# A one-hot expansion on TensorE: two fp32r matmuls on a split gate in place of one fp32 matmul, one-hots built four tokens at a time

## The chip, the cores and the metric

The kernel runs on one core of a Trainium2 chip. The metric is the device time of one execution in microseconds (us), as a median of several runs; lower is better. The engines are TensorE (PE in the profile, with its weight loads shown as PEld), VectorE (DVE), ScalarE (ACT), GpSimd (POOL) and SyncE (SP), which only issues transfers here.

## The reference, cut to what matters

The program is a two-layer trunk over 512 tokens with a model width of 1024: a mixer, a PEER feed-forward and a gated embedding in each layer. The change lies in the PEER part, which both layers run:

```python
def peer(h, w_q, sub_k1, sub_k2, u, v):
    ...
    top_s, pos = lax.top_k(cand_s, PEER_TOPK)            # 16 of 256 for each of 8 heads
    idx = jnp.take_along_axis(cand_i, pos, axis=-1)      # i1 * 128 + i2: one of 16384 experts
    gate = jax.nn.softmax(top_s.astype(F32), axis=-1)
    ...
        act = jax.nn.gelu(jnp.einsum('tkd,td->tk', u[ix], hx), approximate=False) * gx
        return jnp.einsum('tk,tkd->td', act, v[ix])
```

The kernel gathers nothing. It computes gelu(u h) for all 16384 experts, multiplies by a gate that is zero for every expert a token did not choose, and multiplies the result by all of v. The dense gate of one token is a 128 by 128 matrix: the sum over its 128 choices s of gate[s] at row i2[s], column i1[s].

## The kernel before, in words

Every large product is made of fp32r matmuls. A "unit" is one weight tile of 128 by 1024 that SyncE loads into `w_raw`. ScalarE copies it to `w_hi`, which rounds it to fp32r (`split_hi`, L142), VectorE subtracts to get `w_lo` (`split_lo`, L149), and TensorE multiplies it in 24 matmuls of 128x512: 8 tiles times hi·hi, hi·lo and lo·hi (`product`, L156). `w_raw` has 4 slots, `w_hi` and `w_lo` have 2.

The PEER part of a layer runs as four blocks, one behind the other, with a barrier of all engines between them: `peer_topk`, `peer_decode`, `peer_gates` and `peer_values`. All but the last work through units of u, 128 in all; `ACT gelu` (L847) takes each unit's result from PSUM. `peer_decode` finishes with the table `selected`: for each choice s (a partition) and each token, the first key, the second key and the gate. TensorE turns three 128x512 arrays into PSUM (L1074), and VectorE copies them out (L1121).

`peer_gates` (L1129) works through 96 units, and between them makes the dense gates of the 512 tokens, four tokens ("a four") at a time. For each token:

- VectorE builds `first_hot` (L1182), 128x128, with partition s holding gate[s] at column i1[s] and 0 elsewhere;
- GpSimd builds `second_hot` (L1211), with partition s holding 1 at column i2[s];
- TensorE multiplies them (L1231), in fp32; the 4 results of a four fill one PSUM bank, and two banks alternate;
- ScalarE copies the bank into `gate_group` (L1250), from where GpSimd stores it 32 tokens at a time (L1192).

Both one-hot rings hold 16 tokens, so both builders may be four fours ahead of TensorE. The loop has 8 rounds of 12 units; a round has 16 fours, spread by `fours(k)` behind units k = 0 to 9: one four behind units 0, 2, 5 and 7, two behind units 1, 3, 4, 6, 8 and 9, none behind units 10 and 11. Each engine's order within unit k is written by hand:

- TensorE: product of unit k, then the fours of k.
- ScalarE: `w_hi` of unit k + 1 (once unit k - 1 has been multiplied), gelu of unit k and its store, then the copies of the fours of k.
- VectorE: `w_lo` of unit k + 1, then the builds of the fours of k.
- GpSimd: only builds and stores, one four after another.

The semaphores are `hot_first` (h1), `hot_second` (h2), `gate_summed` (gm, matmuls done) and `gate_copied` (gc, bank free).

Of the kernel before, what the change touches and what calls it, by code (L numbers as in the profile page):

```python
# [18 lines left out]
F32 = mybir.dt.float32  # L19
# [6 lines left out]
P = 128  # L26
T = 512
# [1001 lines left out]
def peer_decode(p, b, rows, us, n0, nxt):  # L1029


    nc = p.nc
    names = ("gate_shifted", "gate_exp", "dec_ready", "dec_turned")
    gs, ge, dr, dt = (p.sig(n) for n in names)
    S = PEER_HEADS * SEL
    NS = TT * S
    N, u0 = 12, p.unit
    with ExitStack() as ctx:  # L1038
# [4 lines left out]
        gsum = p.sb("gate_sum", [P, TT * PEER_HEADS], ctx=ctx)  # L1043
        gx = p.sb("gate_terms", [P, NS], ctx=ctx)
        block = ctx.enter_context(nc.Block())

# [32 lines left out]
        def _(dve):  # L1079
# [40 lines left out]
            v.memset(b["sel"][:, :, T:], 0.0)  # L1120
            link(v.tensor_copy(b["sel"][:, :, 0:T], p.ps[:, 2:5, :]))  # L1121
            link.done()
            assert next(los, None) is None
    for s in (gs, ge, dr, dt):
        s.base += 1
# [3 lines left out]
def peer_gates(p, b, rows, us, n0, gates, nxt):  # L1129
# [5 lines left out]
    names = ("hot_first", "hot_second", "gate_summed", "gate_copied", "gate_stored0", "gate_stored1",  # L1135
             "gate_keys", "gate_zeroed")
    h1, h2, gm, gc, gd0, gd1, gk, gz = (p.sig(n) for n in names)
    gd = (gd0, gd1)
# [13 lines left out]
    with ExitStack() as ctx:  # L1152
        o1 = p.sb("first_hot", [P, R, KEYS], ctx=ctx)
        o2 = p.sb("second_hot", [P, R, KEYS], ctx=ctx)
        held = p.sb("wait_holder", [P, Q], ctx=ctx)
        kb = p.sb("token_keys", [P, 2, 3, TG], ctx=ctx)
        gb = p.sb("gate_group", [P, 2, KEYS, TG], ctx=ctx)
# [4 lines left out]
        def _(dve):  # L1162
            v = nc.vector
            v.tensor_copy(kb[:, 0, :, :], sel[:, :, 0:TG]).then_inc(gk.sem, 1)
            with dve.Fori(0, NS) as g:
                for k in range(UN):
                    p.split_lo(dve, g * UN + u0 + k + 1, (u0 + k + 1) % RAW)
                    for q in fours(k):
# [8 lines left out]
                        if q % 8 == 0:  # L1177
                            dve.wait_ge(gk.sem, g * 2 + gk.base + q // 8 + 1)
                        dve.wait_ge(gm.sem, g * TS + gm.base + 4 * q + 4)
                        for t in range(4 * q, 4 * q + 4):  # L1180
                            c = kb[:, t // TG, :, t % TG:t % TG + 1]
                            ins = v.tensor_scalar(o1[:, t % R, :], p.iota[:, :], c[:, 0, :], c[:, 2, :],  # L1182
                                                  ALU.is_equal, ALU.mult)
                        ins.then_inc(h1.sem, 4)

# [34 lines left out]
        @block.tensor  # L1220
        def _(pe):
            pe.sem_inc(gm.sem, R)
            with pe.Fori(0, NS) as g:
                for k in range(UN):
                    rows.multiply(pe, g * UN + n0 + k, (n0 + k) % 2, g * UN + u0 + k, (u0 + k) % RAW)
                    for q in fours(k):
                        pe.wait_ge(h1.sem, g * TS + h1.base + 4 * q + 4)
                        pe.wait_ge(h2.sem, g * TS + h2.base + H0 + 4 * q + 4)
                        pe.wait_ge(gc.sem, g * Q + gc.base + q + 1)
                        for r in range(4):  # L1230
                            ins = nc.tensor.matmul(p.ps[:, 2 + q % 2, r * KEYS:(r + 1) * KEYS],  # L1231
                                                   o2[:, (4 * q + r) % R, :], o1[:, (4 * q + r) % R, :],
                                                   start=True, stop=True)
                        ins.then_inc(gm.sem, 4)
# [21 lines left out]
        def _(sp):  # L1256
# [7 lines left out]
            p.unit -= NS * UN  # L1264
    h1.base += T
    h2.base += T + H0
    gm.base += T + R
# [552 lines left out]
def ffn(p, layer, nxt):  # L1820
# [4 lines left out]
    with ExitStack() as outer:  # L1825
        b = {"sel": p.sb("selected", [P, 3, T + TG], ctx=outer)}
        rows = Rows(p, d["acts"], p.sb("gelu", [P, 2, T], ctx=outer))
# [141 lines left out]
```

## Time and profile before

| | |
|---|---|
| median of 3 runs | 5001.21 us (4999.61 to 5001.91) |
| span of the profiled execution | 4997.8 us |
| TensorE, matmuls busy | 4569.2 us, 91% of the span |
| VectorE busy | 2514.1 us, 50% |
| ScalarE busy | 1829.0 us, 37% |
| GpSimd busy | 848.8 us, 17% |

The span runs from the first to the last instruction of one profiled execution; the time of that same execution outside the profiler isn't given, so the median of the runs stands in for it: it is 3.4 us above the span. Busy time counts the instructions of an engine; matmuls are pipelined and each one's end is modelled, so consecutive matmuls overlap in the records, and the distance between their starts, not their duration, is what one costs. The two runs of `peer_gates` lie at about 1041 to 1695 us and 3522 to 4176 us of the span.

### The profile page before, as it was taken

To read this page: it belongs to the slowest core of one execution; us is meant where nothing else is said; L and a number is where in the kernel's file an instruction comes from. 1 tells how busy PE (TensorE), PEld (TensorE's weight loads), DVE (VectorE), ACT (ScalarE), POOL (GpSimd) and SP (SyncE) were. 2 spreads that over 40 slices of the span, in tenths; PEclk is the share of its full clock that TensorE was granted. 3 is DMA by queue.
4 is the path that set the end of the run, shared out by engine and by line. 5 is a ranking of instruction groups with operands and counts; after the bars stand their busy time and mean duration, and the time that the engine had idled before them with its cause. 6 is when DMAs were issued, how large, how long until landed. Compare 5 with 4: busy or idle time off the path is not lost. (4 is left out here: it accounts for less than half of the span.)

```text
span 4997.8 us, 64109 instructions
## 1 busy us (share of the span) xinstructions
PE 4569.2 (91%) x20773; PEld 3674.5 (74%) x20773; DVE 2514.1 (50%) x5390; ACT 1829.0 (37%) x2430; POOL 848.8 (17%) x1435
## 2 busy tenths in 40 slices
PE   7877789989999899999869898899999998999997
PEld 5744467778888688888657776677788886888885
DVE  3453439854344444444466566498444434444444
ACT  2223223334444333333345355333344443333323
POOL 0001000055555200000000000000655651000000
PEclk9958999999999999999989999999999999999998
DMA  2200022344454655554211221233444446555531
GB/s 98 72 0 0 21 84 101 113 157 170 167 181 167 222 198 197 192 184 148 72 51 64 71 67 55 84 103 116 170 168 170 164 170 225 189 197 197 197 130 63
DMA packets 176896, 649.26 MB, mean 130 GB/s; under 512 B 16944, under 2 KB 17072, under 8 KB 171696
## 3 DMA queue, kind: packets, MB, share of 16 engines
q1 hardware_dynamic: 100944, 371.41, 22.0%
q0 software_dynamic: 39008, 209.72, 12.1%
q10 hardware_dynamic: 36864, 67.13, 3.5%
q8 instruction: 42, 0.69, 0.1%
q14 instruction: 38, 0.31, 0.0%
HBM read 503.48 MB, written 144.70 MB: 130 GB/s over the span
## 5 line engine op out<-in xcount | busy, mean ns | idle before, releaser
L166 PE MATMUL ps<-h_hi,w_hi 128*128 128x512 f32 x4296 | 1713.8, 399 | 152.4 <-PEq L233 52.2
L152 DVE TENSOR_TENSOR w_lo<-w_raw,w_hi 128x1024 fp32r<-128x1024 f32 x694 | 863.5, 1244 | 1709.3 <-ACT w_hi L146 1706.9
L166 PE MATMUL ps<-h_hi,w_lo 128*128 128x512 f32 x4296 | 1688.2, 393 | 0.0
L166 PE MATMUL ps<-h_lo,w_hi 128*128 128x512 f32 x4296 | 1685.6, 392 | 0.0
L166 PEld LDWEIGHTS ps<-h_hi,w_hi 128*128 128x128 f32 x4296 | 816.2, 190 | 334.1 <-issue 114.7
L146 ACT ACTIVATE w_hi<-w_raw 128x1024 fp32r<-128x1024 f32 x694 | 736.8, 1062 | 856.0 <-PE ps L166 755.9
L166 PEld LDWEIGHTS ps<-h_hi,w_lo 128*128 128x128 f32 x4296 | 813.7, 189 | 175.2
L166 PEld LDWEIGHTS ps<-h_lo,w_hi 128*128 128x128 f32 x4296 | 816.0, 190 | 163.1
L1211 POOL TENSOR_SCALAR second_hot<-iota,token_keys 128x128 f32<-128x128 f32 x1024 | 676.1, 676 | 0.0
L166 PE MATMUL ps<-y_hi,w_hi 128*128 128x512 f32 x1216 | 478.3, 393 | 54.4 <-DVE y_lo L1350 48.3
L166 PE MATMUL ps<-y_lo,w_hi 128*128 128x512 f32 x1216 | 476.8, 392 | 0.0
L166 PE MATMUL ps<-y_hi,w_lo 128*128 128x512 f32 x1216 | 476.5, 392 | 0.0
L847 ACT ACTIVATE gelu<-ps 128x512 f32<-128x512 f32 x256 | 153.1, 598 | 761.2 <-PE ps L166 760.9
L1250 ACT ACTIVATE gate_group<-ps 128x512 f32<-128x512 f32 x256 | 270.1, 1136 | 110.5 <-PE ps L1231 98.6
L166 PEld LDWEIGHTS ps<-y_hi,w_hi 128*128 128x128 f32 x1216 | 230.5, 190 | 107.4 <-issue 49.5
L1189 POOL MEMSET gate_group<- 128x8192 f32 x2 | 13.9, 6935 | 1711.5 <-POOLq L1038 1711.5
L1182 DVE TENSOR_SCALAR first_hot<-iota,token_keys 128x128 f32<-128x128 f32 x1024 | 286.4, 349 | 0.0
L1231 PEld LDWEIGHTS ps<-first_hot,second_hot 128*128 128x128 f32 x2048 | 251.1, 192 | 31.5 <-issue 22.8
L1231 PE MATMUL ps<-first_hot,second_hot 128*128 128x128 f32 x2048 | 262.8, 279 | 7.7 <-POOL second_hot L1211 7.5
L166 PEld LDWEIGHTS ps<-y_hi,w_lo 128*128 128x128 f32 x1216 | 230.6, 190 | 48.4
L166 PEld LDWEIGHTS ps<-y_lo,w_hi 128*128 128x128 f32 x1216 | 230.7, 190 | 47.3
L1326 POOL DMA_DIRECT2D gelu_block<-acts x30 | 26.5, 885 | 1125.3 <-DVE h_lo L1350 576.1
(270 smaller groups left out, 3324.9 us busy)
## 6 DMA issues: line engine op xcount, KB each, us to landing
w_raw<-in_u SPq DMA_DIRECT2D x256, 512.0 KB, 3.5
w_raw<-in_v SPq DMA_DIRECT2D x256, 512.0 KB, 3.5
gates<-gate_group POOLq DMA_DIRECT2D x36, 2048.0 KB, 7.8
acts<-gelu ACTq DMA_DIRECT2D x256, 256.0 KB, 2.1
gate_block<-gates POOLq DMA_DIRECT2D x32, 2048.0 KB, 18.1
gelu_block<-acts POOLq DMA_DIRECT2D x30, 2048.0 KB, 11.8
w_raw<-in_od_in SPq DMA_DIRECT2D x65, 512.0 KB, 3.5
w_raw<-in_ev_in SPq DMA_DIRECT2D x33, 512.0 KB, 3.4
```

Of the source, the lines that this page charges most:

```text
L146: self.nc.scalar.activation(self.wh[:, slot % SPL, :], self.raw[:, slot, :], ACT.Copy).then_inc(self.sig("w_hi_ready").sem, 1)
L152: self.nc.vector.tensor_tensor(self.wl[:, slot % SPL, :], self.raw[:, slot, :], self.wh[:, slot % SPL, :].bitcast(F32), ALU.subtract).then ...
L166: ins = self.nc.tensor.matmul(out, a[:, s, w], b[:, k, :], start=first and j == 0 and m == 0, stop=last and j == n - 1 and m == 2)
L847: p.nc.scalar.activation(self.ga[:, s, :], p.ps[:, s, :], ACT.Gelu).then_inc(self.ge.sem, 1)
L1182: ins = v.tensor_scalar(o1[:, t % R, :], p.iota[:, :], c[:, 0, :], c[:, 2, :], ALU.is_equal, ALU.mult)
L1189: nc.gpsimd.memset(gb[:, :, :, :], 0.0).then_inc(gz.sem, 1)
L1211: ins = nc.gpsimd.tensor_scalar(o2[:, t % R, :], p.iota[:, :], kb[:, t // TG, 1, t % TG:t % TG + 1], None, ALU.is_equal)
L1231: ins = nc.tensor.matmul(p.ps[:, 2 + q % 2, r * KEYS:(r + 1) * KEYS], o2[:, (4 * q + r) % R, :], o1[:, (4 * q + r) % R, :], start=True, st ...
L1250: nc.scalar.activation(gb[:, half, :, at:at + 4].rearrange("p a t -> p t a"), p.ps[:, 2 + q % 2, :].rearrange("p (t a) -> p t a", t=4), AC ...
L1326: pool.dma_start(at[:, 1 - s, :, :], rows[:, bass.ds(i * B + B, B), :]).then_inc(bl[1 - s].sem, 16)
```

## The change

The gate of each choice is split at the end of `peer_decode` into a part rounded to fp32r and the rest, so `selected` and `token_keys` get a fourth row. `first_hot` becomes two arrays, `first_hot_hi` and `first_hot_lo`, both fp32r, and `second_hot` becomes fp32r. TensorE makes two fp32r matmuls for each token, which add up in PSUM, where it made one fp32 matmul. VectorE builds for a four at once: one comparison into `first_found` (128x512), then two products with the two gate parts, with a semaphore, `hot_found`, between the comparison and the products, where it made four instructions of 128x128. GpSimd's, ScalarE's and SyncE's instructions keep their number and order.

```diff
@@ peer_decode, VectorE, the end
-            link(v.tensor_copy(b["sel"][:, :, 0:T], p.ps[:, 2:5, :]))
+            v.tensor_copy(b["sel"][:, 0:2, 0:T], p.ps[:, 2:4, :])
+            v.tensor_copy(gr[:, :], p.ps[:, 4, :]).then_inc(gh.sem, 1)
+            dve.wait_ge(gh.sem, gh.at(1))
+            v.tensor_copy(b["sel"][:, 2, 0:T], gr[:, :].bitcast(F32))
+            link(v.tensor_tensor(b["sel"][:, 3, 0:T], p.ps[:, 4, :], gr[:, :].bitcast(F32), ALU.subtract))
@@ peer_gates
-        o1 = p.sb("first_hot", [P, R, KEYS], ctx=ctx)
-        o2 = p.sb("second_hot", [P, R, KEYS], ctx=ctx)
+        eq = p.sb("first_found", [P, 2, 4, KEYS], ctx=ctx)
+        o1h = p.sb("first_hot_hi", [P, R, KEYS], F32R, ctx=ctx)
+        o1l = p.sb("first_hot_lo", [P, R, KEYS], F32R, ctx=ctx)
+        o2 = p.sb("second_hot", [P, R, KEYS], F32R, ctx=ctx)
@@ peer_gates, VectorE
+                        half, at = divmod(4 * q, TG)
+                        four = [kb[:, half, i, at:at + 4].unsqueeze(2).to_broadcast([P, 4, KEYS])
+                                for i in (0, 2, 3)]
+                        keys = p.iota[:, :].unsqueeze(1).to_broadcast([P, 4, KEYS])
+                        v.tensor_tensor(eq[:, q % 2, :, :], four[0], keys, ALU.is_equal).then_inc(hf.sem, 1)
                         dve.wait_ge(gm.sem, g * TS + gm.base + 4 * q + 4)
-                        for t in range(4 * q, 4 * q + 4):
-                            c = kb[:, t // TG, :, t % TG:t % TG + 1]
-                            ins = v.tensor_scalar(o1[:, t % R, :], p.iota[:, :], c[:, 0, :], c[:, 2, :],
-                                                  ALU.is_equal, ALU.mult)
-                        ins.then_inc(h1.sem, 4)
+                        dve.wait_ge(hf.sem, g * Q + hf.base + q + 1)
+                        r = 4 * q % R
+                        v.tensor_tensor(o1h[:, r:r + 4, :], eq[:, q % 2, :, :], four[1], ALU.mult)
+                        v.tensor_tensor(o1l[:, r:r + 4, :], eq[:, q % 2, :, :], four[2], ALU.mult
+                                        ).then_inc(h1.sem, 4)
@@ peer_gates, TensorE
                         for r in range(4):
-                            ins = nc.tensor.matmul(p.ps[:, 2 + q % 2, r * KEYS:(r + 1) * KEYS],
-                                                   o2[:, (4 * q + r) % R, :], o1[:, (4 * q + r) % R, :],
-                                                   start=True, stop=True)
+                            out, t = p.ps[:, 2 + q % 2, r * KEYS:(r + 1) * KEYS], (4 * q + r) % R
+                            nc.tensor.matmul(out, o2[:, t, :], o1h[:, t, :], start=True, stop=False)
+                            ins = nc.tensor.matmul(out, o2[:, t, :], o1l[:, t, :], start=False, stop=True)
                         ins.then_inc(gm.sem, 4)
```

On TensorE, the matmuls of one four in `peer_gates` (the names read output, then moving and stationary operand), before and now:

```order
-L1227 ISA
-L1228 REGISTER_ALU [waits hot_first]
-L1229 ISA [waits hot_second]
-L1231 MATMUL ps<-first_hot,second_hot 128x128 [waits gate_copied]
-L1231 MATMUL ps<-first_hot,second_hot 128x128 x3
+L1239 ISA
+L1240 REGISTER_ALU [waits hot_first]
+L1241 ISA [waits hot_second]
+L1244 MATMUL ps<-first_hot_hi,second_hot 128x128 [waits gate_copied]
+L1245 MATMUL ps<-first_hot_lo,second_hot 128x128
```

The last two rows stand four times in the changed kernel, so four matmul instructions become eight, behind the same waits.

On VectorE, one unit with two fours in `peer_gates`, before:

```order
L151 REGISTER_ALU
L152 TENSOR_TENSOR w_lo<-w_raw,w_hi 128x1024 [waits w_hi_ready]
L1179 REGISTER_ALU
L1182 TENSOR_SCALAR first_hot<-iota,token_keys 128x128 [waits gate_summed]
L1182 TENSOR_SCALAR first_hot<-iota,token_keys 128x128 x3
L1179 REGISTER_ALU
L1182 TENSOR_SCALAR first_hot<-iota,token_keys 128x128 [waits gate_summed]
L1182 TENSOR_SCALAR first_hot<-iota,token_keys 128x128 x3
```

And now:

```order
L151 REGISTER_ALU
L152 TENSOR_TENSOR w_lo<-w_raw,w_hi 128x1024 [waits w_hi_ready]
L1190 TENSOR_TENSOR first_found<-token_keys,iota 128x512
L1191 REGISTER_ALU
L1192 REGISTER_ALU [waits gate_summed]
L1194 TENSOR_TENSOR first_hot_hi<-first_found,token_keys 128x512 [waits hot_found]
L1195 TENSOR_TENSOR first_hot_lo<-first_found,token_keys 128x512
L1190 TENSOR_TENSOR first_found<-token_keys,iota 128x512
L1191 REGISTER_ALU
L1192 REGISTER_ALU [waits gate_summed]
L1194 TENSOR_TENSOR first_hot_hi<-first_found,token_keys 128x512 [waits hot_found]
L1195 TENSOR_TENSOR first_hot_lo<-first_found,token_keys 128x512
```

The place of the builds, behind `w_lo`, is the same; eight instructions of 128 columns became six of 512.

On VectorE, the end of `peer_decode`, now (before, L1121 copied all three arrays, 128x3x512, in one instruction):

```order
L1121 MEMSET selected 128x4x32 [waits dve_chain,dec_turned]
L1122 COPY selected<-ps 128x2x512
L1123 CAST gate_rounded<-ps 128x512
L1125 COPY selected<-gate_rounded 128x512 [waits gate_halved]
L1126 TENSOR_TENSOR selected<-ps,gate_rounded 128x512
```

One copy became two copies, a cast and a subtraction, in front of the barrier that closes the block.

## Rows read from the trace of the kernel before

**Rows 1.** Profile page: busy us of each engine, share of the span, instructions.

```profile
PE 4569.2 (91%) x20773; PEld 3674.5 (74%) x20773; DVE 2514.1 (50%) x5390; ACT 1829.0 (37%) x2430; POOL 848.8 (17%) x1435
```

**Rows 2.** Busy time by stretch: us from:to, length, each engine's us, clock, DMA share, GB/s.

```profile
422.00:424.00 2.00, 1.41 (x9) 1.40 (x10) 0.27 (x2) 0.30 (x1) 0.00 (x0) 0.50 0.00 0
450.00:570.00 120.00, 110.50 (x438) 64.70 (x436) 50.61 (x101) 32.95 (x66) 21.93 (x28) 1.00 0.00 0
1200.00:1400.00 200.00, 200.00 (x1036) 169.38 (x1036) 82.02 (x195) 86.17 (x100) 111.71 (x201) 1.00 0.48 170
```

**Rows 3.** Waits of TensorE, 1045 to 1690 us: total us, times, longest.

```profile
PE ps L1231 <- POOL second_hot L1211: 3.7, 1, 3.7
PE ps L1231 <- DVE first_hot L1182: 0.3, 1, 0.3
```

**Rows 4.** Costliest groups on the page: count | busy us, mean ns | idle before.

```profile
L1231 PE MATMUL ps<-first_hot,second_hot 128*128 128x128 f32 x2048 | 262.8, 279 | 7.7 <-POOL second_hot L1211 7.5
```

**Rows 5.** Timeline of TensorE's matmuls, 1207 to 1217 us: start, us, what.

```profile
1208.00 1.09 PE L1231 MATMUL ps<-first_hot,second_hot 128*128 128x128 f32 x8
1208.85 0.48 PE L166 MATMUL ps<-h_hi,w_hi 128*128 128x512 f32 x1
...
1214.42 1.95 PE L1231 MATMUL ps<-first_hot,second_hot 128*128 128x128 f32 x16
```

**Rows 6.** Timeline of ScalarE, 1209 to 1218 us.

```profile
1209.61 1.13 ACT L1250 ACTIVATE gate_group<-ps 128x512 f32<-128x512 f32 x1 [0.71 <-PE ps L1231]
1210.52 1.08 ACT L146 ACTIVATE w_hi<-w_raw 128x1024 fp32r<-128x1024 f32 x1
```

**Rows 7.** Timeline of VectorE, 1211 to 1222 us.

```profile
1211.63 1.23 DVE L152 TENSOR_TENSOR w_lo<-w_raw,w_hi 128x1024 fp32r<-128x1024 f32 x1 [3.92 <-ACT w_hi L146]
1212.77 2.14 DVE L1182 TENSOR_SCALAR first_hot<-iota,token_keys 128x128 f32<-128x128 f32 x8
1218.79 1.46 DVE L152 TENSOR_TENSOR w_lo<-w_raw,w_hi 128x1024 fp32r<-128x1024 f32 x1 [3.89 <-ACT w_hi L146]
```

**Rows 8.** Timeline of GpSimd, 1209 to 1222 us.

```profile
1209.18 0.20 POOL L1209 TENSOR_TENSOR wait_holder<-ones 128x1 f32<-128x1 f32 x1 [12.26 <-PE ps L1231]
...
1215.75 2.35 POOL L1211 TENSOR_SCALAR second_hot<-iota,token_keys 128x128 f32<-128x128 f32 x4
...
1218.24 3.07 POOL L1211 TENSOR_SCALAR second_hot<-iota,token_keys 128x128 f32<-128x128 f32 x4
```

**Rows 9.** Timeline of VectorE in other stages, 1790 and 978 us.

```profile
1791.49 0.68 DVE L1346 TENSOR_TENSOR gelu_block<-gelu_block,gate_block 128x512 f32<-128x512 f32 x1
1792.09 0.68 DVE L1350 TENSOR_TENSOR y_lo<-gelu_block,y_hi 128x512 fp32r<-128x512 f32 x1
...
978.42 2.28 DVE L1113 TENSOR_TENSOR pos_equal<-pos_equal,key_index 128x2048 f32<-128x2048 f32 x1
980.74 2.29 DVE L1117 TENSOR_REDUCE keys_found<-pos_equal 128x128 f32<-128x2048 f32 x1
```

**Rows 10.** Weight loads by form, full clock, 450 to 580 and 1200 to 1400 us.

```profile
L734 PEld LDWEIGHTS ps<-incl,decays_all 128*128 128x128 f32 x170 | 32.3, 190 | 16.3 <-issue 6.7
L723 PEld LDWEIGHTS ps<-ssd_weights,x_dt 128*64 128x64 f32 x122 | 13.6, 135 | 23.3 <-DVE ssd_weights L806 13.1 <-issue 5.3
...
L166 PEld LDWEIGHTS ps<-h_lo,w_hi 128*128 128x128 f32 x239 | 45.0, 188 | 8.7
```

**Rows 11.** Timeline of the weight loads at 423 and 1216 us.

```profile
422.94 0.54 PEld L701 LDWEIGHTS ps<-ident,dt_raw 16*128 16x128 f32 x4
...
1216.10 0.19 PEld L166 LDWEIGHTS ps<-h_hi,w_hi 128*128 128x128 f32 x1
1216.21 0.19 PEld L166 LDWEIGHTS ps<-h_lo,w_hi 128*128 128x128 f32 x1
```

**Rows 12.** VectorE groups by form: copies of 1536 and 512 columns.

```profile
L1713 DVE COPY qk_rows<-ps 128x512 f32<-128x512 f32 x32 | 21.8, 682 | 29.6 <-PE ps L166 29.6
...
L1121 DVE COPY selected<-ps 128x1536 f32<-128x1536 f32 x2 | 3.4, 1694 | 0.0
```

More of the change, by code:

```diff
@@ L1032, in peer_decode @@
     nc = p.nc
-    names = ("gate_shifted", "gate_exp", "dec_ready", "dec_turned")
-    gs, ge, dr, dt = (p.sig(n) for n in names)
+    names = ("gate_shifted", "gate_exp", "dec_ready", "dec_turned", "gate_halved")
+    gs, ge, dr, dt, gh = (p.sig(n) for n in names)
     S = PEER_HEADS * SEL
@@ L1044, in peer_decode @@
         gx = p.sb("gate_terms", [P, NS], ctx=ctx)
+        gr = p.sb("gate_rounded", [P, T], F32R, ctx=ctx)
         block = ctx.enter_context(nc.Block())
@@ L1120, in _ @@
             v.memset(b["sel"][:, :, T:], 0.0)
-            link(v.tensor_copy(b["sel"][:, :, 0:T], p.ps[:, 2:5, :]))
+            v.tensor_copy(b["sel"][:, 0:2, 0:T], p.ps[:, 2:4, :])
[3 more added lines that the diff above has]
+            link(v.tensor_tensor(b["sel"][:, 3, 0:T], p.ps[:, 4, :], gr[:, :].bitcast(F32), ALU.subtract))
             link.done()
             assert next(los, None) is None
-    for s in (gs, ge, dr, dt):
+    for s in (gs, ge, dr, dt, gh):
         s.base += 1
@@ L1135, in peer_gates @@
     names = ("hot_first", "hot_second", "gate_summed", "gate_copied", "gate_stored0", "gate_stored1",
-             "gate_keys", "gate_zeroed")
-    h1, h2, gm, gc, gd0, gd1, gk, gz = (p.sig(n) for n in names)
+             "gate_keys", "gate_zeroed", "hot_found")
+    h1, h2, gm, gc, gd0, gd1, gk, gz, hf = (p.sig(n) for n in names)
     gd = (gd0, gd1)
@@ L1152, in peer_gates @@
     with ExitStack() as ctx:
-        o1 = p.sb("first_hot", [P, R, KEYS], ctx=ctx)
-        o2 = p.sb("second_hot", [P, R, KEYS], ctx=ctx)
+        eq = p.sb("first_found", [P, 2, 4, KEYS], ctx=ctx)
+        o1h = p.sb("first_hot_hi", [P, R, KEYS], F32R, ctx=ctx)
+        o1l = p.sb("first_hot_lo", [P, R, KEYS], F32R, ctx=ctx)
+        o2 = p.sb("second_hot", [P, R, KEYS], F32R, ctx=ctx)
         held = p.sb("wait_holder", [P, Q], ctx=ctx)
-        kb = p.sb("token_keys", [P, 2, 3, TG], ctx=ctx)
+        kb = p.sb("token_keys", [P, 2, 4, TG], ctx=ctx)
         gb = p.sb("gate_group", [P, 2, KEYS, TG], ctx=ctx)
@@ L1265, in peer_gates @@
     h1.base += T
+    hf.base += T // 4
     h2.base += T + H0
@@ L1825, in ffn @@
     with ExitStack() as outer:
-        b = {"sel": p.sb("selected", [P, 3, T + TG], ctx=outer)}
+        b = {"sel": p.sb("selected", [P, 4, T + TG], ctx=outer)}
         rows = Rows(p, d["acts"], p.sb("gelu", [P, 2, T], ctx=outer))
```

## The prediction, made before the changed kernel ran

> **What bounds the kernel now.** I read the page first: TensorE is busy 91% of the span, twice VectorE's 50% [rows 1]. The change lies in `peer_gates`, so the stretch view of that block comes next: from 1200 to 1400 us TensorE's matmuls are busy all 200 us at full clock, VectorE 82 us, GpSimd 112 us [rows 2]. TensorE's waits in that block, from 1045 to 1690 us, come to 4.0 us, of which 0.3 us is for VectorE's `first_hot` [rows 3]. So TensorE's own issue rate bounds the block, and everybody else seems to have time.
>
> That is an average, and the question is how much of VectorE's idle time lies where its new work goes. The timelines of one stretch tell it. I measure from E, the end of the last one-hot matmul of a unit, as the row of matmuls shows it (1208.00 + 1.09 = 1209.09 us [rows 5]).
>
> TensorE's own path from E: the next product's first matmul starts at 1208.85, which is E - 0.24, the first one-hot matmul behind it at 1214.42, 5.57 later, so at E + 5.33. Sixteen one-hot records last 1.95 us [rows 5]. A unit with two fours therefore ends at E' = E + 5.33 + 1.95 = E + 7.28, and one with a single four (1.09 us) at E + 6.42.
>
> The other path from E goes round through three engines. GpSimd, which waits for the same semaphore, starts at 1209.18, E + 0.09 [rows 8], so ScalarE can start the copy of the last four at E + 0.1. `w_hi` follows the copy by 0.91 (1209.61 to 1210.52 [rows 6]): E + 1.01. `w_lo` follows `w_hi` by 1.11 (to 1211.63): E + 2.12, and the first build follows `w_lo` by 1.14 (to 1212.77): E + 3.26 [rows 6, 7]. Two fours of builds last 2.14 [rows 7]: done at E + 5.40, when TensorE wants the first of them at E + 5.33 and the second at E + 6.2. So this circle has about 0.9 us in hand before it holds TensorE for the first four (half of 2.14) and 0.8 for the second. (Today ScalarE is later than that, since its gelu, not E, sets when it copies; the slack is smaller still.) The rings that hold four fours don't help: the builds of unit k stand behind `w_lo` of unit k + 1, which stands behind `w_hi`, which stands behind the copies of the fours of k - 1.
>
> **TensorE's part.** One fp32 matmul of 128 columns is two records, each with its weight load: 2048 records for 1024 tokens [rows 4]. In the row of sixteen the starts are (1.95 - 0.28) / 15 = 0.112 us apart [rows 4, 5]. The new fp32r matmuls are also 2048, one record each, as those of L166 are. No row shows an fp32r matmul of 128 columns. From one side: those of 512 columns start about 0.23 us apart (5.57 us for 24), so if columns alone set the pace, 128 would take about 0.06. From the other: the weight load. At full clock a load of 64 columns of fp32 lasts 135 ns and one of 128 lasts 190, so 64 columns are 55 ns and 128 are 110; the fp32r loads of L166 last 188, the same [rows 2, 10]. After a burst of one-hot matmuls two fp32r loads start 0.11 us apart (1216.10, 1216.21 [rows 11]), where no long matmul stands between. And that a load alone can set the pace is in the four loads of L701, which feed matmuls of 16 columns: (0.54 - 0.22) / 3 = 0.107 us apart, at half clock (a transpose's load, of 0.22, so it serves for the rule, not for the price) [rows 2, 11]. So I take 0.11 us, the load's, for the new matmuls: 2048 x 0 = no gain. The ends for the range are 0.06, which would be worth 2048 x 0.055 = 113 us if nothing else held TensorE, and 0.213, if fp32r at this width paid fp32's two records' worth per matmul: +209 us.
>
> [...]
>
> **VectorE's part.** Today a four costs 2.14 / 2 = 1.07 us, 1.11 alone. New: three operations on two tensors of 512 columns. The nearest rows last 0.68 and start 0.60 apart (1791.49, 1792.09), with an fp32r output too; a dependent one starts 0.04 after the end (978.42 + 2.28 = 980.70, next 980.74) [rows 9]. One four: 0.68 + 0.04 + 0.60 + 0.68 = 2.00. The next four's comparison starts 0.08 before that end: + 1.92. In the circle above: first four ready at E + 3.26 + 2.00 = E + 5.26, second at E + 7.18. TensorE wants the first at E + 5.33: just met. It wants the second at E + 6.2 and gets it at E + 7.28 (0.1 for the semaphore), and its eight matmuls last 1.09 (x8 row): E' = E + 8.37 against E + 7.28. That is +1.09 us for each unit with two fours. There are 6 in a round, 8 rounds, 2 layers: 96 x 1.09 = 105 us. Units with one four: the first is just met, nothing. Each stall delays E, and so ScalarE's copy, `w_hi` and `w_lo` behind it, which is why it isn't caught up in the next unit: product and circle both start from E.
>
> **GpSimd in the circle.** `w_lo` lasts 1.23 alone, and 1.46 where GpSimd is building (1218.79 beside 1218.24); GpSimd's four lasts 3.07 there and 2.35 alone [rows 7, 8]. So the two take turns, and each two-tensor operation of VectorE that meets GpSimd's pays up to 0.23. Before, this delay had slack. Now `w_lo`'s 0.23 is on the circle, and one or so of the builds behind it meets the tail of GpSimd's work. I take 0.3 us for 9 units of a round: 0.3 x 9 x 16 = 43 us. Bounds: nothing, and 0.23 for `w_lo` and two of the builds, 0.69 x 9 x 16 = 99 us. GpSimd itself stays hidden: some 16 x 2.7 = 43 us of a round of 80. "GPSIMD Engine Reference" of the Trainium skill (Specifications) says that VectorE instructions with two SBUF inputs contend for GpSimd's interfaces; the 1.46 agrees.
>
> **Small parts.** The copies of `token_keys` stand between `w_lo` and the builds in two two-four units of a round; at about 0.16 each before the next instruction starts (an estimate: the new row widens them a little), 2 x 0.16 x 16 = 5 us. End of `peer_decode`: before 1.69 for 1536 columns; new: 512 columns cost (1694 - 682) / 2 = 0.51 more each [rows 12], so 1.19 for 1024, a cast of 0.68, a copy of at most 0.68, a subtraction of about 0.68, less 0.08 for each overlap: 3.0. Nothing hides it, since the barrier follows. +1.3 x 2 = 3 us.
>
> **Sum.** 0 + 105 + 43 + 5 + 3 = +156 us. On the profile's span, 4997.8 + 156 = 5154; the median of the runs stands 3.4 above the span: 5157 us, 3.1% slower. The main case's own range goes from no GpSimd term (5114) to its upper bound (5213).
>
> **The rivals.**
> - *The matmul pace falls to 0.06, and VectorE still holds TensorE.* For: the product's columns. Against: the loads [rows 10, 11]. The second four of a two-four unit still comes at E + 7.28, but lasts about 0.39 less (seven distances of 0.055): +0.70 each for 6; the four others save 0.38 each. A round: 4.2 - 1.5 = 2.7, with the GpSimd term and copies 5.7, times 16, + 3 = 94 us: 5095. Chance 0.15.
> - *The matmuls take 0.213 each.* First four 0.8 longer, so a round is about 6 x 1.8 + 4 x 0.8 + 3 = 17 us longer, times 16 = +272: 5276. Chance 0.09.
> - *Faster.* One mechanism: pace 0.06 with VectorE off the path. It decides at the circle's length: with two fours the six operations may take 3.92 - 0.70 = 3.2 us, about 0.53 each instead of 0.64, for a full gain of some 110 us, 4895. For: VectorE has 118 of 200 us idle. Against: every row of 512 fp32 columns with two inputs shows 0.60 apart or more. Chance 0.04.
> - *No change:* pace 0.11 and the circle turns out slacker than I draw it, since the copies start as soon as each bank is full. Chance 0.03.
> - *The clock.* The new idle of TensorE is about 1.1 us in 8.4. From 450 to 570 us it idled 9.5 of 120 us at full clock [rows 2], so I expect none lost; if the clock falls now and then, add 20 to 80 us. Chance 0.06, up to about 5235.
>
> **How the numbers follow.** The main case has 0.63, the pace of 0.06 0.15, 0.213 0.09, the clock 0.06. The point is the main case's. The range takes in the main case's bounds, the 0.06 case and most of the clock's: 5088 to 5228; left out are 0.213, faster, no change and tails. Within 0.2% is about what a measurement here can tell from no change; 0.93 slower, 0.03 same, 0.04 faster.
>
> **What would show it.** Starts of one-hot matmuls 0.11 us apart right behind each other. TensorE's waits in the block: some 65 to 75 us a layer before L1244, for `first_hot_lo`. Builds 2.0 us per four. The block about 75 us longer in each layer, the rest of the span the same but for 1.3 us at the end of each `peer_decode`. A pace far from 0.11, or waits of a few us only, would make it wrong.

## The result and the profile after

The changed kernel takes 5173.9 us (median of 4 runs, 5168.37 to 5186.79) against 5000.51 us for the kernel before (4 runs on the same chip, 4999.61 to 5001.91): a ratio of 1.0348, 95% interval 1.0336 to 1.036. It is 3.5% slower, where 3.1% was forecast, and lies 16.9 us above the forecast's point.

The page of the changed kernel, busy us of each engine, beside [rows 1]:

```profile
span 5167.9 us, 64115 instructions
PE 4638.0 (90%) x20773; PEld 3696.9 (72%) x20773; DVE 2736.1 (53%) x5140; ACT 1836.8 (36%) x2430; POOL 979.4 (19%) x1435
```

TensorE has exactly as many matmul records as before, 20773. The span grew by 170.1 us. From the first to the last one-hot matmul a layer took 628.6 us before, and 716.4 and 710.0 now (from the starts of those matmuls in the trace), so 169 of the 170 us lie in the two runs of `peer_gates`.

Busy time by stretch, the columns as in [rows 2]; the first row answers to the third there:

```profile
1200.00:1400.00 200.00, 185.51 (x905) 151.89 (x904) 100.37 (x137) 77.33 (x88) 119.14 (x181) 0.97 0.41 144
1045.00:1770.00 725.00, 676.65 (x3294) 554.65 (x3295) 363.09 (x492) 279.59 (x317) 428.20 (x651) 0.97 0.43 152
```

TensorE was busy all 200 us and is now busy 185.51, with 905 records where there were 1036. VectorE works half of the time and yet holds TensorE. The clock is 0.97 where it was 1.00.

TensorE's waits in the block of layer 0, beside [rows 3]:

```profile
PE ps L1244 <- DVE first_hot_lo L1195: 47.4, 71, 1.0
PE ps L1244 <- POOL second_hot L1223: 5.2, 1, 5.2
```

A wait for VectorE of 0.3 us, once, has become 71 waits of together 47.4 us. They count only from the modelled end of the record before, which lasts 0.28 us where matmuls start 0.11 apart, so each stall behind a one-hot matmul costs 0.17 us more than its wait: together about 71 x 0.17 = 12 us.

TensorE's one-hot matmuls around 1202 us (start, length, what, idle before), to be laid beside [rows 5]:

```profile
1196.02 0.27 PE L1245 MATMUL ps<-first_hot_lo,second_hot 128*128 128x128 f32 x1
...
1202.06 0.32 PE L1244 MATMUL ps<-first_hot_hi,second_hot 128*128 128x128 f32 x1 [0.22 <-DVE first_hot_lo L1195]
...
1203.99 0.32 PE L1244 MATMUL ps<-first_hot_hi,second_hot 128*128 128x128 f32 x1 [0.82 <-DVE first_hot_lo L1195]
...
1204.82 0.28 PE L1245 MATMUL ps<-first_hot_lo,second_hot 128*128 128x128 f32 x1
...
1210.55 0.32 PE L1244 MATMUL ps<-first_hot_hi,second_hot 128*128 128x128 f32 x1
...
1212.54 0.32 PE L1244 MATMUL ps<-first_hot_hi,second_hot 128*128 128x128 f32 x1 [0.89 <-DVE first_hot_lo L1195]
1213.37 0.27 PE L1245 MATMUL ps<-first_hot_lo,second_hot 128*128 128x128 f32 x1
```

A unit's first four comes nearly in time, its second four does not. The unit that ends at 1204.82 + 0.28 = 1205.10 us (this is E for the next one) is followed round the circle by these rows of ScalarE

```profile
1205.13 1.12 ACT L1262 ACTIVATE gate_group<-ps 128x512 f32<-128x512 f32 x1 [0.88 <-PE ps L1245]
1206.03 1.08 ACT L146 ACTIVATE w_hi<-w_raw 128x1024 fp32r<-128x1024 f32 x1
```

and of VectorE, to be laid beside [rows 7], with the six new builds:

```profile
1207.14 1.23 DVE L152 TENSOR_TENSOR w_lo<-w_raw,w_hi 128x1024 fp32r<-128x1024 f32 x1 [3.38 <-ACT w_hi L146]
1208.28 0.69 DVE L1190 TENSOR_TENSOR first_found<-token_keys,iota 128x512 f32<-128x512 f32 x1
1209.00 0.69 DVE L1194 TENSOR_TENSOR first_hot_hi<-first_found,token_keys 128x512 fp32r<-128x512 f32 x1
1209.61 0.69 DVE L1195 TENSOR_TENSOR first_hot_lo<-first_found,token_keys 128x512 fp32r<-128x512 f32 x1
1210.21 0.78 DVE L1190 TENSOR_TENSOR first_found<-token_keys,iota 128x512 f32<-128x512 f32 x1
1211.02 0.69 DVE L1194 TENSOR_TENSOR first_hot_hi<-first_found,token_keys 128x512 fp32r<-128x512 f32 x1
1211.63 0.68 DVE L1195 TENSOR_TENSOR first_hot_lo<-first_found,token_keys 128x512 fp32r<-128x512 f32 x1
```

Copy at E + 0.03, `w_hi` E + 0.93, `w_lo` E + 2.04, first build E + 3.18, first four built at 1210.30 = E + 5.20 and its matmul at E + 5.45; second four built at 1212.31 and its matmul at 1212.54 = E + 7.44; the unit ends at 1213.37 + 0.27 = 1213.64 = E + 8.54. VectorE then has nothing to do until the next `w_hi`. That is the circle of the prediction, and the numbers below say where it was drawn a little too short.

### The profile page after: what moved, and what is told of

The parts are those of the page before. It is cut to its first block and busy times, and to the rows that moved or that the text cites. A ratio compares the mean times of both kernels' runs of the same rounds, so it can differ in the third digit from the quotient of the medians.

```text
span 5167.9 us, 64115 instructions
## 1 busy us (share of the span) xinstructions
PE 4638.0 (90%) x20773; PEld 3696.9 (72%) x20773; DVE 2736.1 (53%) x5140; ACT 1836.8 (36%) x2430; POOL 979.4 (19%) x1435
## 5 line engine op out<-in xcount | busy, mean ns | idle before, releaser
L1223 POOL TENSOR_SCALAR second_hot<-iota,token_keys 128x128 fp32r<-128x128 f32 x1024 | 774.3, 771 | 0.0
L166 PE MATMUL ps<-y_hi,w_hi 128*128 128x512 f32 x1216 | 478.1, 393 | 53.6 <-DVE y_lo L1363 47.4
L1244 PE MATMUL ps<-first_hot_hi,second_hot 128*128 128x128 f32 x1024 | 255.1, 288 | 105.0 <-DVE first_hot_lo L1195 94.1
L1244 PEld LDWEIGHTS ps<-first_hot_hi,second_hot 128*128 128x128 f32 x1024 | 197.9, 193 | 170.4 <-issue 169.3
L1245 PE MATMUL ps<-first_hot_lo,second_hot 128*128 128x128 f32 x1024 | 247.3, 279 | 0.0
```

What stands on the lines that cost most here:

```text
L166: ins = self.nc.tensor.matmul(out, a[:, s, w], b[:, k, :], start=first and j == 0 and m == 0, stop=last and j == n - 1 and m == 2)
L1223: ins = nc.gpsimd.tensor_scalar(o2[:, t % R, :], p.iota[:, :], kb[:, t // TG, 1, t % TG:t % TG + 1], None, ALU.is_equal)
L1244: nc.tensor.matmul(out, o2[:, t, :], o1h[:, t, :], start=True, stop=False)
L1245: ins = nc.tensor.matmul(out, o2[:, t, :], o1l[:, t, :], start=False, stop=True)
```

## The experiments

The diffs are against the changed kernel unless the text says otherwise.

**Which half of the change costs.** The first kernel keeps the old builds (into `first_hot_hi`, fp32r) and makes both matmuls with them, so the gate isn't split and the product comes out doubled:

```diff
-                        v.tensor_tensor(eq[:, q % 2, :, :], four[0], keys, ALU.is_equal).then_inc(hf.sem, 1)
...
+                        for t in range(4 * q, 4 * q + 4):
+                            c = kb[:, t // TG, :, t % TG:t % TG + 1]
+                            ins = v.tensor_scalar(o1h[:, t % R, :], p.iota[:, :], c[:, 0, :], c[:, 2, :],
+                                                  ALU.is_equal, ALU.mult)
+                        ins.then_inc(h1.sem, 4)
...
-                            ins = nc.tensor.matmul(out, o2[:, t, :], o1l[:, t, :], start=False, stop=True)
+                            ins = nc.tensor.matmul(out, o2[:, t, :], o1h[:, t, :], start=False, stop=True)
```

> TensorE's part without VectorE's: the one-hots are built as before the change (four instructions of 128 columns, now with an fp32r output), and TensorE makes two fp32r matmuls per token, both of them with the same one-hot, so the gates come out twice as large; the end of peer_decode keeps the change. The theory that a weight load of 0.11 us sets the pace: starts 0.11 us apart, 5000 + 3 for peer_decode = 5003 us. The rival that the columns set it (0.06 us): up to 113 us less, about 4890. The rival that fp32r at 128 columns pays double: about +209.

Measured: 5002.84 us (10 runs, 5000.04 to 5004.68) against 5001.35, ratio 1.0003 [0.9993, 1.0012]. Its one-hot matmuls, on the timeline of TensorE:

```profile
1305.84 0.22 PE L1239 MATMUL ps<-first_hot_hi,second_hot 128*128 128x128 f32 x1
1305.90 0.28 PE L1240 MATMUL ps<-first_hot_hi,second_hot 128*128 128x128 f32 x1
1306.01 0.27 PE L1239 MATMUL ps<-first_hot_hi,second_hot 128*128 128x128 f32 x1
1306.12 0.28 PE L1240 MATMUL ps<-first_hot_hi,second_hot 128*128 128x128 f32 x1
```

The starts are 0.11 us apart, the two records' distance of before, except for the first pair (0.06). Their loads start 0.11 apart too (1305.73, 1305.84, 1305.95), but the first began under the long matmul ahead; it is so in 139 of the 158 one-hot groups that begin without a wait at full clock. TensorE's half of the change neither costs nor gains.

The second kernel does the other half: arrays in fp32, new builds, and one fp32 matmul per token with `first_hot_hi`, so the low part of the gate is built and not used.

```diff
-        o1h = p.sb("first_hot_hi", [P, R, KEYS], F32R, ctx=ctx)
-        o1l = p.sb("first_hot_lo", [P, R, KEYS], F32R, ctx=ctx)
-        o2 = p.sb("second_hot", [P, R, KEYS], F32R, ctx=ctx)
+        o1h = p.sb("first_hot_hi", [P, R, KEYS], ctx=ctx)
+        o1l = p.sb("first_hot_lo", [P, R, KEYS], ctx=ctx)
+        o2 = p.sb("second_hot", [P, R, KEYS], ctx=ctx)
...
-                            nc.tensor.matmul(out, o2[:, t, :], o1h[:, t, :], start=True, stop=False)
-                            ins = nc.tensor.matmul(out, o2[:, t, :], o1l[:, t, :], start=False, stop=True)
+                            ins = nc.tensor.matmul(out, o2[:, t, :], o1h[:, t, :], start=True, stop=True)
```

> VectorE's part without TensorE's: one-hots in fp32, built by the three 128x512 operations, and one fp32 matmul per token on the first product alone, so the gates lack their small second part. The theory of the circle (copy, w_hi, w_lo, builds): the whole loss is here, 5165 to 5175 us. The rival that the new matmuls or their waits cost something themselves: visibly less, below 5120.

Measured: 5160.6 us (4 runs, 5154.29 to 5162.35), ratio 1.0316 [1.0299, 1.0333]. TensorE's wait in the block of layer 0:

```profile
PE ps L1244 <- DVE first_hot_lo L1195: 48.1, 71, 0.9
```

The same 71 waits as in the changed kernel. VectorE's builds, with the longer end of `peer_decode`, make 159 of the 173 us; both stretches of one-hots last 705.7 us, 77 more than before. The other 13 us are taken up below.

**Whether it is the work or its place.** If the circle is the cause, VectorE's same operations should cost nothing where they don't stand behind `w_lo` on the way to the same unit's fours. This kernel builds the fours of unit k + 1 behind `w_lo` of unit k + 1, those of the first unit ahead of the loop (with the two semaphores' bases moved by one four, and a four too many at each round's end, which is the first of the next round):

```diff
+            build(0, 0)
...
-                    for q in fours(k):
+                    for q in (fours(k + 1) if k + 1 < UN else (Q,)):
+                        build(g, q)
...
-    h1.base += T
-    hf.base += T // 4
+    h1.base += T + 4
+    hf.base += T // 4 + 1
```

> The changed kernel with the same instructions on VectorE, but the builds of the fours of unit k + 1 standing behind w_lo of unit k + 1, where those of unit k stood; one extra four is built at the end and not used. Theory of the circle: the builds have a whole product of slack, TensorE's waits for first_hot_lo go to nearly nothing and the time to about 5003 to 5010 us. The rival that VectorE's or GpSimd's amount of work, or their shared access, holds TensorE: still above 5100.

Measured: 5002.05 us (10 runs, 4999.76 to 5005.61), ratio 1.0001 [0.9991, 1.0011]. All of TensorE's waits in the block, and its stretch:

```profile
PE ps L1249 <- POOL second_hot L1228: 6.3, 1, 6.3
```

```profile
1045.00:1690.00 645.00, 636.13 (x3304) 544.71 (x3304) 378.76 (x499) 278.56 (x320) 494.31 (x658) 0.99 0.48 175
```

VectorE is busy 378.76 us of 645, more densely than in the changed kernel, and none of the 71 waits is left. So the 173 us were not VectorE's work but the order in which it does it.

**The price of one more operation.** If the circle is closed by VectorE, each further operation on it is paid in full for nearly every four. The changed kernel with a third product per four, into an array that nobody reads:

```diff
                        v.tensor_tensor(o1h[:, r:r + 4, :], eq[:, q % 2, :, :], four[1], ALU.mult)
+                        v.tensor_tensor(o1x[:, r:r + 4, :], eq[:, q % 2, :, :], four[2], ALU.mult)
```

> The changed kernel with a third product of 128x512 per four on VectorE, into an array that nobody reads: 0.60 us more per four. Theory of the circle: all of it is on TensorE's path, 1.2 us for each of the 96 units with two fours and 0.6 for each of the 64 with one, 154 us: 5174 + 154 = 5328. The rival that the loss came from something else in the change (the split, fp32r outputs, the new semaphore): less than half of that.

Measured: 5366.32 us (4 runs, 5364.79 to 5368.13), ratio 1.073 [1.0712, 1.0748]: 192 us more than the changed kernel. The size was missed, and the stretch view shows by what:

```profile
1045.00:1850.00 805.00, 696.29 (x3224) 570.70 (x3225) 439.74 (x613) 275.16 (x313) 433.31 (x657) 0.92 0.37 135
```

The clock, 0.97 in the changed kernel, is 0.92 here; 122 us of each layer's stretch ran at the lower level, where it was 45 and 31 us. The added operations alone would be 256 x 0.61 = 156 us by the distance of their starts, about what was expected (154). The units whose clock stayed up agree: against the changed kernel's they are longer by 1.2 us (two fours behind two, only two such units), 1.1 (two behind one), 0.7 (one behind two) and 0.6 (the turn of a round), which sums to about 151 us for both layers. The rest, some 40 us, came with the fallen clock.

The same operation in the kernel that builds one unit ahead:

> The same third product in the kernel that builds one unit ahead. Theory: VectorE then has four operations per four, about 58 of 78 us in a round, and a product's length of slack, so nothing or a few us: 5002 to 5010. The rival that amounts of work on VectorE and GpSimd, which take turns, bind: clearly above, 5040 or more.

Measured: 5001.39 us (10 runs, 4995.72 to 5007.61), ratio 1.0001 [0.9991, 1.0011]. The identical operation costs 192 us in one place and nothing in the other.

**GpSimd's part.** The forecast had 43 us for VectorE and GpSimd taking turns. A kernel whose GpSimd builds one token of each four, which TensorE then uses for all four (so three of four tokens get another's second key), takes three quarters of that work away:

```diff
-                    for t in range(4 * q, 4 * q + 4):
+                    for t in (4 * q,):
...
+                            t4 = 4 * q % R
+                            nc.tensor.matmul(out, o2[:, t4, :], o1h[:, t, :], start=True, stop=False)
+                            ins = nc.tensor.matmul(out, o2[:, t4, :], o1l[:, t, :], start=False, stop=True)
```

> The changed kernel with GpSimd building the one-hot of the first token of each four only, which TensorE uses for all four, so three of four tokens get their gates in wrong rows. GpSimd's builds then seldom meet VectorE's operations. The prediction's term for the two taking turns, 43 us: about 5130. What the durations of VectorE's operations in the profile after say, 12 us: about 5160.

Measured: 5178.25 us (4 runs, 5174.81 to 5180.4), ratio 1.0351 [1.0334, 1.0368]: no gain. But GpSimd's part can't be read from it, as its clock fell for longer than the changed kernel's (42 and 53 us of the two stretches instead of 45 and 31). So the same edit was made on the kernel with the builds alone, whose clock stays up:

> The builds alone with fp32 matmuls, whose clock stayed up, and GpSimd building one one-hot of each four (three of four tokens get their gates in wrong rows, and the small second part is left out). Against the builds alone, 5160.6 us, this leaves out what the taking of turns with GpSimd costs and nothing of the clock. The predicted term: 43 us less, 5118. The 12 us that the durations of VectorE's operations summed to: 5149. If they meet only where VectorE has time: 5160.

Measured: 5153.62 us (5 runs, 5150.5 to 5154.8), ratio 1.0302 [1.0288, 1.0316]. Against 5160.6 that is 7 us for three quarters of GpSimd's work. The intervals of the two ratios overlap, so the 7 is rough, but 43 is excluded; in the two traces the stretches of one-hots are shorter by 3.1 and 2.7 us. Groups of the kernel with the builds alone, 1045 to 1755 us (count | busy us, mean ns | idle before):

```profile
L1223 POOL TENSOR_SCALAR second_hot<-iota,token_keys 128x128 f32<-128x128 f32 x512 | 393.8, 783 | 0.0
L152 DVE TENSOR_TENSOR w_lo<-w_raw,w_hi 128x1024 fp32r<-128x1024 f32 x94 | 116.7, 1241 | 342.2 <-ACT w_hi L146 342.2
L1190 DVE TENSOR_TENSOR first_found<-token_keys,iota 128x512 f32<-128x512 f32 x128 | 89.3, 698 | 0.0
```

And with a quarter of GpSimd's builds:

```profile
L1223 POOL TENSOR_SCALAR second_hot<-iota,token_keys 128x128 f32<-128x128 f32 x125 | 75.3, 602 | 0.0
L152 DVE TENSOR_TENSOR w_lo<-w_raw,w_hi 128x1024 fp32r<-128x1024 f32 x94 | 115.2, 1226 | 343.9 <-ACT w_hi L146 343.9
L1190 DVE TENSOR_TENSOR first_found<-token_keys,iota 128x512 f32<-128x512 f32 x127 | 87.0, 685 | 0.0
```

They do meet, but it is GpSimd that pays, 783 ns for 602; VectorE pays 15 ns of `w_lo` and 13 of a comparison. One `w_lo` of 1.46 us [rows 7] was not typical of the circle.

**The pace of the matmuls.** Whether columns or the weight load set 0.11 us: first, one fp32r matmul of 128 columns per token, with the old builds (unsplit gate), so half the loads:

```diff
-                            nc.tensor.matmul(out, o2[:, t, :], o1h[:, t, :], start=True, stop=False)
-                            ins = nc.tensor.matmul(out, o2[:, t, :], o1l[:, t, :], start=False, stop=True)
+                            ins = nc.tensor.matmul(out, o2[:, t, :], o1h[:, t, :], start=True, stop=True)
```

> As the run of the matmuls alone, but one fp32r matmul of 128 columns per token, so the second part of the gate is left out. Weight loads halve to 1024. If each matmul with its load costs 0.11 us, 1024 x 0.11 = 113 us less than 5003: 4890 us, starts 0.11 us apart. If the pace were one of TensorE's columns at 0.06, the run of two would have shown it.

Second, one matmul of 256 columns per token, in place of the two (it multiplies two tokens' arrays, so its results are not the gates):

```diff
+                            out, t = p.ps[:, 2 + q % 2, (r % 2) * 256:(r % 2) * 256 + 256], (4 * q + r) % R
+                            two = o1h[:, t - t % 2:t - t % 2 + 2, :].rearrange("p t k -> p (t k)")
+                            ins = nc.tensor.matmul(out, o2[:, t, :], two, start=True, stop=True)
```

> One fp32r matmul per token again, but 256 columns wide (the one-hots of two neighbouring tokens, written over each other in PSUM, so the gates come out wrong). Theory of the load: 256 columns go in the time of one load, starts 0.11 us apart as with 128, 4890 us. Rival, that an fp32r column costs twice at narrow widths and the load nothing: starts 0.22 us apart, 5003 us.

Measured: 4964.91 us (2 runs; ratio 0.9926 [0.9907, 0.9946]) and 4962.24 us (2 runs; 0.9921 [0.9901, 0.9941]). Rows of TensorE, of the kernel with 128 columns

```profile
1310.02 0.56 PE L1239 MATMUL ps<-first_hot_hi,second_hot 128*128 128x128 f32 x4
1310.76 0.66 PE L1239 MATMUL ps<-first_hot_hi,second_hot 128*128 128x128 f32 x4 [0.19 <-DVE first_hot_hi L1189]
```

and with 256:

```profile
1310.18 0.64 PE L1240 MATMUL ps<-first_hot_hi,second_hot 128*128 128x256 f32 x4
1310.98 0.74 PE L1240 MATMUL ps<-first_hot_hi,second_hot 128*128 128x256 f32 x4 [0.17 <-DVE first_hot_hi L1189]
```

Twice the columns, and the row of four is 0.08 us longer; from the second matmul of a group on, the median distance of starts is 0.112 us with 128 columns and 0.119 with 256. The first pair, whose loads had a start under the product, is mostly 0.06 apart with 128 columns and 0.12 with 256. So 128 columns of fp32r by themselves take 0.06 us, and at 128 columns it is the load that sets 0.11; at 256 columns and load take about the same. The times missed what was expected for them: half the records should have given 1024 x 0.11 = 113 us, and gave 36. The idle times at the ends of the second rows say where it stopped: with TensorE faster, even the old builds come late (40.1 us of waits for `first_hot_hi` in the whole kernel). With 128 columns a unit with two fours has half the loads, worth 8 x 0.112 = 0.9 us, and became shorter by 0.36 us on average behind a single four and by 0.17 behind two. The circle of the kernel before was nearly closed already: the slack of 0.8 to 0.9 us that the prediction read off was too large.

**Both together.** bf16 for `first_hot_hi`, `first_hot_lo`, `second_hot` and the rounded gate; the gate becomes two bf16 parts, less exact than two fp32r ones. First on the changed kernel:

```diff
-        o1h = p.sb("first_hot_hi", [P, R, KEYS], F32R, ctx=ctx)
-        o1l = p.sb("first_hot_lo", [P, R, KEYS], F32R, ctx=ctx)
-        o2 = p.sb("second_hot", [P, R, KEYS], F32R, ctx=ctx)
+        o1h = p.sb("first_hot_hi", [P, R, KEYS], BF16, ctx=ctx)
+        o1l = p.sb("first_hot_lo", [P, R, KEYS], BF16, ctx=ctx)
+        o2 = p.sb("second_hot", [P, R, KEYS], BF16, ctx=ctx)
```

> The changed kernel with the one-hots and the two parts of the gate in bf16 in place of fp32r; VectorE's operations and their place are unchanged. If bf16 weights load faster, starts about 0.06 us apart, and the circle still holds TensorE: ten units of a round save 0.38 each, 16 rounds, 61 us below 5174: about 5113, and less saved if the clock falls more often. If the loads cost the same, 5174.

and then with the builds one unit ahead as well:

> The bf16 parts and the builds one unit ahead together. With starts about 0.06 us apart and no waits for first_hot_lo: 2048 x 0.05 = 100 us below the kernel before, about 4900 us. If the loads cost the same as fp32r's: 5003. If another wait appears in its place (ScalarE's copies, GpSimd's builds), between the two.

Measured: 5123.4 us (4 runs, 5121.5 to 5133.21), ratio 1.025 [1.0233, 1.0267]; and 4906.05 us (4 runs, 4904.46 to 4909.03), ratio 0.981 [0.9793, 0.9826], 1.9% faster than the kernel before and the best of all kernels here. TensorE's matmuls in it:

```profile
1208.00 0.23 PE L1250 MATMUL ps<-first_hot_hi,second_hot 128*128 128x128 bf16 x1
1208.07 0.22 PE L1251 MATMUL ps<-first_hot_lo,second_hot 128*128 128x128 bf16 x1
1208.12 0.22 PE L1250 MATMUL ps<-first_hot_hi,second_hot 128*128 128x128 bf16 x1
```

0.056 us apart (median), half of fp32r's 0.112. In place, bf16 gains only 50 us where 61 were expected: TensorE then waits longer for the same builds (61.6 us in layer 0 in place of 47.4), and 15.8 us for ScalarE's copies. With the builds one unit ahead it gains 96.

**The clock.** What parts the changed kernel (5173.9) from the builds alone (5160.6)? The same stretch of the changed kernel

```profile
1225.00:1245.00 20.00, 18.41 (x85) 14.84 (x84) 10.75 (x15) 7.43 (x9) 9.44 (x16) 0.91 0.60 213
```

and of the kernel with the builds alone and fp32 matmuls:

```profile
1225.00:1245.00 20.00, 18.40 (x91) 14.92 (x91) 9.10 (x12) 7.86 (x9) 7.84 (x15) 1.00 0.63 223
```

A mean clock of 0.91 in 20 us is 3.6 us at the lower level (1.2 GHz) and the rest at 2.4. In the changed kernel, one such fall follows a unit whose second four stood still for 0.82 us:

```profile
1239.35 0.32 PE L1244 MATMUL ps<-first_hot_hi,second_hot 128*128 128x128 f32 x1 [0.82 <-DVE first_hot_lo L1195]
...
1240.29 0.65 PE L166 MATMUL ps<-h_hi,w_hi 128*128 128x512 f32 x1
1240.73 0.63 PE L166 MATMUL ps<-h_lo,w_hi 128*128 128x512 f32 x1
```

The product's starts are 0.43 us apart there instead of 0.23. The time at the lower level in a layer's stretch tells which cause it takes: 3 us before, 5.5 with the new matmuls alone, 4 with the new builds alone (stalls, fp32 matmuls), 6.6 with everything but the stalls (one unit ahead), 45 and 31 with both, 28 with bf16 matmuls and stalls, 122 with fp32r and longer stalls. Only the fp32r or bf16 one-hot matmuls together with the stalls do it. Why a stall of the same length among fp32 matmuls does not, the runs don't tell. The price is 5173.9 - 5160.6 = 13 us. That it is the clock's, and not the fp32r matmuls' own, the units show: where the clock stayed up throughout a unit, it takes the same on average in the changed kernel and in the builds alone (8.76 and 8.78 us with two fours behind a single one, 8.55 and 8.60 behind two, 6.64 and 6.59 with one behind two). The 40 units in which it fell took together about 16 us more than others of their kind, and the two stretches are 14.9 us longer. Some of the fallen clock is free, because TensorE would have waited anyway.

## Why the prediction was right, and which terms were mis-sized

**The bound.** Right. The block was TensorE's, with less than 1 us of slack in a circle that no average shows: VectorE at 41% of the stretch's time before and 50% after.

**TensorE's part, 0 us.** Right: 1.5 us, interval -3.5 to +6 (ratio 1.0003), and the pace 0.112 us. The rival with 0.06 falls, and so does 0.213 (which was to be two records' worth; by [rows 5] that is 0.224). A faster pace alone would have brought little: one matmul less per token gave 36 us, not 113.

**VectorE's circle, 105 + 5 us.** The mechanism, its place and most of the units that pay were right, the size too small. Medians of the trace, from E, for a unit with two fours: one behind a unit with two fours ends at E + 7.41 before and E + 8.56 now (+1.15; I had +1.09); one behind a unit with a single four ends at E + 7.28 and E + 8.80 (+1.52). Single-four units behind two-four ones went from 6.41 to 6.54 (+0.13; I had 0). A round has 2, 4 and 3 of these: 2.3 + 6.1 + 0.4 = 8.8 us, times 16 = 141, in which GpSimd's few microseconds are contained; the stretches of the kernel with the builds alone are 154 longer, and the other 13 lie at the turn of a round (third step below). Without GpSimd's 7 the circle costs 147; I had 6 x 1.09 + 0.3 for the copies = 6.9 a round, 110. The three steps that failed in it:

- From a build's end to the first matmul that waits for it I took 0.1 us, as GpSimd's start [rows 8] had it. It is 0.22 to 0.25: 1212.31 to 1212.54 in the rows after.
- I let ScalarE's copy start at E + 0.1. Behind a single four it starts at E + 0.24, as these rows of the changed kernel's ScalarE show, where that unit's last matmul ended at 1196.02 + 0.27 = 1196.29:

```profile
1195.33 0.60 ACT L847 ACTIVATE gelu<-ps 128x512 f32<-128x512 f32 x1 [3.55 <-PE ps L166]
1196.08 0.34 ACTq L849 DMA_DIRECT2D acts<-gelu  x1
1196.53 1.12 ACT L1262 ACTIVATE gate_group<-ps 128x512 f32<-128x512 f32 x1 [0.61 <-PE ps L1245]
```

The gelu of the unit and the store that ScalarE issues for it stand in front of the copy, and a single four is over before they are done. The prediction named this gelu for the kernel before and then drew the circle without it. For units with two fours, these two steps show in the slack: the second four is built 1.78 us later than before (E + 7.18 for E + 5.40 in the prediction), and units pay 1.15 and 1.52 of it: the circle had about 0.6 and 0.3 us in hand.

- For units with one four I took nothing. Unit 0 of a round, which stands behind units 10 and 11 without fours, pays: from the last one-hot matmul of unit 9 to that of the next unit 0 it is 17.30 us before and 18.20 in the kernel with the builds alone, 0.90 more, 14 times in the two layers = 13 us. These rows of the builds alone show such a turn, ScalarE and then TensorE:

```profile
1137.60 1.06 ACT L146 ACTIVATE w_hi<-w_raw 128x1024 fp32r<-128x1024 f32 x1 [1.02 <-issue]
1142.08 0.71 PE L1244 MATMUL ps<-first_hot_hi,second_hot 128*128 128x128 f32 x4 [0.69 <-DVE first_hot_lo L1195]
```

In both kernels ScalarE is idle 1.02 us there behind unit 11's gelu, so `w_hi` of unit 1 starts 1.8 us after the first matmul of unit 0's product, where in the units behind a two-four one `w_hi` starts 1.2 us after the product's first. The builds behind it, 0.93 us longer now, no longer fit.

**GpSimd in the circle, 43 us.** Wrong in size: about 7 us for three quarters of GpSimd's builds. One row of 1.46 us was taken for each turn; the means were 1241 against 1226 ns, with GpSimd losing the time.

**The copies of `token_keys`, 5 us.** No run measures them by themselves; they stand inside the circle's sum.

**The end of `peer_decode`, 3 us.** Forms of the changed kernel's VectorE (ns minimum/median/maximum):

```profile
L1122 DVE COPY selected<-ps x2: 1161/1161/1161, 1028.8 to 3599.2; 128x1024 f32<-128x1024 f32 x2
L1126 DVE TENSOR_TENSOR selected<-ps,gate_rounded x2: 683/684/684, 1030.9 to 3601.3; 128x512 f32<-128x512 f32 x2
```

The first starts at 1028.8 and the last ends at 1030.9 + 0.68 = 1031.6: 2.8 us against the 1.69 of [rows 12], +1.1 a layer where I had 1.3.

**The clock, none lost.** Wrong: 13 us. I went by a stretch in which TensorE idled 9.5 of 120 us at full clock [rows 2], other matmuls and other gaps, and they did not carry over. The case that came had a chance of only 0.06 in the prediction, and a price of 20 to 80 us that was too high for this kernel; the kernel with one more operation paid 192 - 156 = 36 us.

**The signs to look for.** Starts 0.11 apart: there. Builds 2.0 us a four (1208.28 to 1210.30): there. The block 75 us longer a layer: 87.7 and 81.4, and 77 with the clock up. Waits of 65 to 75 us a layer: the view shows 47.4, since I forecast the whole stall, of which the view leaves out 12 us, and since part of the loss is no wait in the view: a first four at E + 5.45 in place of E + 5.33, and slower matmuls at the low clock.

**The sum.** Without the clock it was 156 and the kernel with the builds alone measured 159. That closeness is luck in its parts: about 36 us too much for GpSimd against about 37 too little for the circle. The excess over the point, 16.9 us, is the clock's 13, the 3 between 156 and 159, and what is left to the scatter of the runs, which follows the clock (5168.37 us at 0.945, 5186.79 at 0.940).

## What to carry to other kernels

An engine that idles half of the time can still be the bound, where its work closes a circle of waits: measure the circle from one event of the bounding engine to its own next one, with every engine's turn in it, and count the slack, before giving it work. If it has none, first ask whether the work can stand one turn earlier; here that was worth all of the 173 us, and made room for a faster matmul; in the order of before, half the fp32r matmuls gained only a third of what their number promised. And before changing a matmul's type to halve its work, look at what the weight load costs, since with fp32r at 128 columns that is what one pays. Last, short stalls that recur can cost more than their length, through the clock, as they did here among fp32r and bf16 matmuls.

## What the runs showed of the hardware

- Loads by form, of the changed kernel (fp32r) and, below, of the bf16 kernel (ns minimum/median/maximum):

```profile
L1245 PEld LDWEIGHTS ps<-first_hot_lo,second_hot x1024: 187/192/338, 1045.1 to 4325.3; 128*128 128x128 f32 x171
```

```profile
L1250 PEld LDWEIGHTS ps<-first_hot_hi,second_hot x1024: 95/98/151, 1051.0 to 4060.9; 128*128 128x128 bf16 x171
```

A weight load of 128 columns lasts 192 ns in fp32r, as in fp32, and 98 in bf16. The matmuls' pace was 0.112 us in fp32r, set by the load, and 0.056 in bf16, which is no more than the 0.06 that 128 columns of fp32r take where their load is out of the way; so what the bf16 load alone would allow, these runs don't show. "TensorE: Matmul & The Clock Gate" of the Trainium skill (Weight-path perf modes) says that the fast load is on with 128 weights of a type that isn't FP32; the two rows agree, and show that fp32r counts with FP32.

- Stalls of 0.8 to 1.0 us took the clock down for 31 to 45 us of a layer with fp32r one-hot matmuls, and for 4 us with fp32 ones (3 us without stalls). With fp32r and stalls of up to 1.5 us it was 122 us.
- VectorE and GpSimd, working at once, share unequally: GpSimd's 128x128 compare went from 602 to 783 ns, VectorE's 128x512 compare from 685 to 698.
- From the end of VectorE's last build to the start of the first waiting matmul it was 0.22 to 0.25 us, and from the modelled end of a two-four unit's last matmul to ScalarE's copy 0.03 to 0.04.
